# Two products of the rotary embedding on GpSimd instead of VectorE, with new orders of work, in a two-layer hybrid decoder

**Trace summary.** The page is one execution under the profiler, slowest core; times in us unless marked ns, Lnnn a source line. Parts: engine busy times, 40 slices in busy tenths (PEclk is TensorE's granted clock), DMA queues, the critical chain, the costliest instruction groups (busy, mean ns, idle before and its releaser), DMA issues. The chain is left out here.

```text
span 1913.1 us, 34237 instructions
## 1 busy us (share of the span) xinstructions
PE 1853.8 (97%) x12950; PEld 1676.2 (88%) x12950; DVE 1250.5 (65%) x1853; ACT 561.1 (29%) x1723; POOL 1063.0 (56%) x1080
## 2 busy tenths in 40 slices
PE   7999999989999999999999999999899999999999
PEld 7999888878999999999999997887677778888887
DVE  6998988866664433433478988998776544444443
ACT  3135575525312210101021246555253122010100
POOL 3655243142667666666666562532537777667664
PEclk9999999989999999999999999999999999999999
DMA  4221011011322222223222211110114222222231
GB/s 173 88 89 67 23 67 46 23 66 45 134 88 88 89 88 88 90 90 118 105 97 88 89 67 45 67 45 23 67 45 153 90 88 88 96 102 88 88 109 66
DMA packets 23869, 156.36 MB, mean 82 GB/s; under 512 B 2896, under 2 KB 3280, under 8 KB 6096
## 3 DMA queue, kind: packets, MB, share of 16 engines
q1 hardware_dynamic: 21744, 147.01, 21.6%
q10 hardware_dynamic: 2016, 7.86, 1.1%
HBM read 150.59 MB, written 4.26 MB: 81 GB/s over the span
## 5 line engine op out<-in xcount | busy, mean ns | idle before, releaser
L599 PE MATMUL psum<-u,w_hi 128*128 128x264 f32 (+1 forms) x4480 | 914.8, 316 | 29.5 <-DMA identb<-identb 12.3
L599 PEld LDWEIGHTS psum<-u,w_hi 128*128 128x128 f32 x4480 | 681.0, 190 | 85.4 <-issue 15.9
L513 POOL TENSOR_TENSOR w_lo<-w_raw,w_hi 128x512 fp32r<-128x512 f32 x440 | 629.0, 1460 | 9.2
L599 PE MATMUL psum<-u,w_lo 128*128 128x264 f32 (+1 forms) x2240 | 567.0, 314 | 0.0
L599 PEld LDWEIGHTS psum<-u,w_lo 128*128 128x128 f32 x2240 | 369.9, 190 | 25.2
L520 POOL TENSOR_TENSOR w_lo<-w_raw,w_hi 128x128 fp32r<-128x128 f32 x384 | 189.5, 534 | 318.3 <-DVE raw L1156 154.8
L659 PE MATMUL psum<-w_hi,u 128*128 128x256 f32 (+1 forms) x1856 | 337.9, 284 | 1.8 <-POOL w_lo L520 1.7
L458 DVE SCALAR_TENSOR_TENSOR psum<-xg,pvec,psum 128x512 f32<-128x512 f32 x440 | 300.3, 750 | 4.2 <-DVE xg L1315 2.2
L510 POOL TENSOR_TENSOR tick<-ones 128x1 f32<-128x1 f32 x110 | 23.4, 213 | 501.5 <-PE psum L599 501.5
L659 PEld LDWEIGHTS psum<-w_hi,u 128*128 128x128 f32 (+1 forms) x1856 | 265.7, 173 | 10.4 <-POOL w_lo L520 2.0
L659 PE MATMUL psum<-w_lo,u 128*128 128x256 f32 (+1 forms) x928 | 260.4, 281 | 0.0
(11 more groups left out here) (183 smaller groups left out, 1981.8 us busy)
## 6 DMA issues: line engine op xcount, KB each, us to landing
w_raw<-w_slabs SPq DMA_DIRECT2D x136, 1024.0 KB, 4.8
h<-x_t SPq DMA_DIRECT2D x4, 528.0 KB, 7.6
h<-x_t ACTq DMA_DIRECT2D x1, 2112.0 KB, 8.3
h_spill<-h ACTq DMA_DIRECT2D x8, 264.0 KB, 2.0
h<-h_spill ACTq DMA_DIRECT2D x1, 2112.0 KB, 8.4
out<-h SPq DMA_DIRECT2D x8, 256.0 KB, 2.0
rows<-rows ACTq DMA_DIRECT2D x2, 512.0 KB, 3.8
pvec<-pvecs ACTq DMA_DIRECT2D x2, 156.5 KB, 3.2
```

What stands on the lines that cost most here:

```text
L513: last = nc.gpsimd.tensor_tensor(w_lo[:, b, c:c + SLAB // 4], w_raw[:, b, c:c + SLAB // 4], w_hi[:, b, c:c + SLAB // 4], ALU.subtract)
L599: last = nc.tensor.matmul(psum[:, 2 * slot + j, 0:n], w[:, b, cut], src[:, part, kc, at0:at0 + n], start=(kc == 0 and m == 0), stop=(kc == ...
```

**Starting point.**

| | before |
|---|---|
| time, median of 3 (lowest to highest) | 1924.57 us (1914.97 to 1925.75) |
| the profiled execution: time, span | 1914.97 us, 1913.1 us |
| TensorE matmul busy | 1853.8 us, 97% |
| VectorE busy | 1250.5 us, 65% |
| GpSimd busy | 1063.0 us, 56% |
| ScalarE busy | 561.1 us, 29% |
| granted TensorE clock, mean | 0.992 of full speed |

**Reference program.**

```python
def rms_norm(t, g, eps=NORM_EPS):
    t32 = t.astype(jnp.float32)
    y = t32 * lax.rsqrt(jnp.mean(t32 * t32, axis=-1, keepdims=True) + eps)
    return (y * g.astype(jnp.float32)).astype(t.dtype)

def apply_rope(t, cos, sin):
    t1, t2 = jnp.split(t32, 2, axis=-1)
    return jnp.concatenate([t1 * c - t2 * s, t2 * c + t1 * s], axis=-1).astype(t.dtype)

for l in range(DEPTH):
    u = rms_norm(h, norm_mix[l])
    glu_in, q, k, v, gates = jnp.split(u @ w_in[l], SPLITS, axis=-1)
    ...   # a: gated linear unit, causal depthwise convolution of 31 taps, layer norm, silu, w_pw
    q = apply_rope(rms_norm(q, q_norm[l]), cos, sin)
    k = apply_rope(rms_norm(k, k_norm[l]), cos, sin)
    o = diff_attention(q, k, v, lam)
    o = rms_norm(o, subln[l], SUBLN_EPS) * (1.0 - lam_init)
    merged = jax.nn.sigmoid(g_conv) * y_conv + jax.nn.sigmoid(g_attn) * o
    h = h + merged @ w_o[l]
    h = h + jnp.square(jax.nn.relu(rms_norm(h, norm_mlp[l]) @ w_up[l])) @ w_down[l]
```

**Patch.** The two half-width products of each rotation (the second half times sine into the first half of `rtmp`, and the first half times sine into its second half) go from VectorE to GpSimd, into a function `turn`, that is called ahead of the remainder of the slab. Two semaphores are added: `turned` (GpSimd to VectorE, rtmp is written) and `scaled` (VectorE to GpSimd, the norm's statistics and `q_scale` are done, ahead of the turn of k). GpSimd also waits for the rotation before (`roped`), since there is one `rtmp`. The strings of MATRIX_ORDER and VECTOR_ORDER are all new.

```diff
-MATRIX_ORDER = [{"first": "T< q T> T T T T< k0 T> s00 k1 T< e00 T> s01 e01 T T s02 e02 T T T< t00 s10 t01 e10 T> pv0 s11 T< e11 T> T< s12 y0 e12 T> T T< t10 t11 T>",
-     "mid": "pv- T T T q T k0 T s00 y- T< e00 T> T s01 k1 e01 T T s02 e02 T s10 T< t00 t01 T> e10 pv0 s11 T< e11 T> T< s12 y0 e12 T> T T< t10 t11 T>",
...
+MATRIX_ORDER = [{"first": "q T T T T k0 T s00 k1 e00 T s01 e01 T T< s02 T> e02 T T t00 s10 t01 e10 pv0 s11 e11 T T s12 T< e12 T> T< y0 T> T< t10 t11 T>",
+     "mid": "pv- T T T q T k0 T s00 T< k1 e00 T> T s01 e01 T T< s02 e02 T> T< y- T> s10 T< t00 T> T< t01 e10 T> pv0 s11 e11 T T s12 e12 y0 T t10 t11",
...
-VECTOR_ORDER = [{"zero": "32 rq 4",
-     "first": "2 stats 1 q rk 3 k0 2 m00 5 m01 3 k1 2 m02 4 c0 4 m10 1 rq 2 m11 sub0 m12 3 c1 6",
-     "mid": "2 stats 4 sub- rk q 3 k0 2 m00 6 m01 7 m02 k1 1 c0 1 m10 8 m11 sub0 m12 2 c1 rq 2",
...
+VECTOR_ORDER = [{"zero": "26 rq 5",
+     "first": "5 stats q 2 rk 2 k0 1 m00 2 m01 k1 4 m02 2 c0 3 m10 7 m11 1 sub0 1 m12 c1 1 rq 1",
+     "mid": "3 stats 2 sub- rk q 3 k0 2 m00 7 m01 1 k1 2 m02 c0 2 m10 rq 7 m11 3 sub0 m12 3 c1",
...
+            def turn(layer, pair, x):
+
+                b_read_wait(pool, b_before(layer, pair) + b_of(layer, "qk"[x]))
+                nth = (layer * 4 + pair) * 2 + x
+                if nth:
+
+                    pool.wait_ge(roped, nth)
+                x4 = raw[:, x].rearrange("p t (g d) -> p t g d", d=HD)
+                t4 = rtmp[:].rearrange("p t (g d) -> p t g d", d=HD)
+                H2 = HD // 2
+                nc.gpsimd.tensor_tensor(t4[:, :, :, 0:H2], x4[:, :, :, H2:HD], mid4(tabs[:, x, 1, :, 0:H2], 4), ALU.mult)
+                nc.gpsimd.tensor_tensor(t4[:, :, :, H2:HD], x4[:, :, :, 0:H2], mid4(tabs[:, x, 1, :, H2:HD], 4), ALU.mult).then_inc(turned, 1)
+
+            pool.wait_ge(const_ready, 1)
...
                             pool.wait_ge(p_ready, layer * HEADS + 2 * pair - 1)
+                        turn(layer, pair, 0)
                     elif x == 1:
+
+                        pool.wait_ge(scaled, layer * 4 + pair + 1)
+                        turn(layer, pair, 1)
 
                         pool.wait_ge(roped, (layer * 4 + pair) * 2 + 2)
...
-                chain.mark(V.tensor_scalar(q_scale[:].rearrange("p t g -> p (t g)"), nw_y[:, 0:G], SCALE, None, ALU.mult))
+                announce(dve, V.tensor_scalar(q_scale[:].rearrange("p t g -> p (t g)"), nw_y[:, 0:G], SCALE, None, ALU.mult), scaled, layer * 4 + pair + 1)
...
                 b_read_wait(dve, b_before(layer, pair) + b_of(layer, "qk"[x]))
+                dve.wait_ge(turned, nth + 1)
                 x4 = raw[:, x].rearrange("p t (g d) -> p t g d", d=HD)
-                t4 = rtmp[:].rearrange("p t (g d) -> p t g d", d=HD)
-                H2 = HD // 2
-                chain.mark(V.tensor_tensor(t4[:, :, :, 0:H2], x4[:, :, :, H2:HD], mid4(tabs[:, x, 1, :, 0:H2], 4), ALU.mult))
-                link(V.tensor_tensor(t4[:, :, :, H2:HD], x4[:, :, :, 0:H2], mid4(tabs[:, x, 1, :, H2:HD], 4), ALU.mult))
                 link(V.tensor_tensor(x4, x4, mid4(tabs[:, x, 0], 4), ALU.mult))
```

More of the change, by code:

```diff
@@ L368, in build @@
         silu_in, silu_hi, cact_ready = sem("silu_in"), sem("silu_hi"), sem("cact_ready")
-        roped, raw_clear = sem("roped"), sem("raw_clear")
+        roped, raw_clear, turned = sem("roped"), sem("raw_clear"), sem("turned")
+        scaled = sem("scaled")
         qk_hi = sem("qk_hi")
```

**Forecast.** TensorE was taken as nearly full in attention, VectorE next, so VectorE's relief of 27.6 us could only cut TensorE's 35.8 idle us; about a third, 12 us, gave 1924.6 - 12 = 1913 us, range 1896 to 1930 us.

**Outcome.** Change in run time: +1.5%.

The changed kernel took 1950.77 us (median; 1945.01 to 1952.68), the kernel before in the same session 1922.6 us (1914.97 to 1925.75): a ratio of 1.0147, 95% interval [1.0109, 1.0185]. It is slower. In the two profiled executions the spans are 1945.5 and 1913.1 us, 32.4 us apart.

The account below looks back on a forecast made before the run.

Parts of the forecast that it names:

- The step that failed: Attention stages: new orders put taps and evictions where the k rope lengthens; about a third of TensorE's 35.8 idle us gained.
- The gain from relieving VectorE: Rope products leaving VectorE, 27.6 us, show only as less TensorE idle time in attention: about 12 us gained.
- this risk: Products on GpSimd can slow VectorE beside them: 512-column addition 1588 ns during weight splits, against 827 ns for 640 columns.
- The price on GpSimd: Rope products on GpSimd, scaled from its 1460 ns subtraction: about 1.8 us each, 3.65 us a pair, about 58 us for 16 pairs.
- That GpSimd had the time: GpSimd can take the products' about 58 us, as it waited 154.8 us for the k rope's end ahead of weight pieces.
- The way to a slower kernel: In each of 8 pairs TensorE waits the whole 3.65 us behind k's product: 29 us in all, 1954 us.
- TensorE's idle time was put mostly at the ends of attention: Most of the 35.8 us at the ends: 6.3 us from 340 to 400, 7.3 us from 1340 to 1400 us.
- the long waits of GpSimd ahead of its weight pieces: GpSimd's 154.8 us of waiting for the k rope's end, taken as time available for the products.

**Why the prediction was wrong.**

The forecast was 1913 us, within 1% or faster; the kernel took 1950.77 us, 1.5% slower (ratio 1.0147 [1.0109, 1.0185]).

The main cause is the new pair of orders, and not the products on GpSimd: the kernel before with only the new orders took 1949.69 us (ratio 1.0129), the changed kernel with before's orders 1921.75 us (ratio 0.9983 [0.9956, 1.0009]). With layer 1's orders put back alone it took 1931.02 us, with layer 0's alone 1937.9 us.

**The step that failed** is the one that let the new orders only fill gaps: it said that taps and evictions would take the place where the rotation had stood, and counted a third of TensorE's 35.8 idle us in the attention windows, 12 us, as gain. The orders got no price of their own, though they rewrite the place of every tile and every VectorE item. They cost about 27 to 29 us. In the trace, where changed kernel and kernel before are 32.4 us apart, this is 17.7 us of longer matmuls, with 75 instead of 31 us at half clock, and 14.7 us more idle time of TensorE. Two sources can be pointed at:

- VectorE instructions that TensorE waits for fall beside GpSimd's dense weight split. A six-column product (maxima times scale, ahead of the exponentials) took 6.24 us, and four passes of the combination of the two softmaxes 6.68 instead of 2.01 us; behind them TensorE waited 5.79 and 5.62 us. Both are there, at 6.69 us each, with the new orders alone. The six-column product is no mark of the new orders only: with the products moved and before's orders one took 6.30 us and TensorE waited 4.19 us, and the kernel was not slower. With before's strings in the gate stages alone the combination was as short as before and layer 1's gate stage 8.8 us shorter, but layer 0's gate stage grew by 11.6 us and the kernel took 1951.27 us.
- Small matmuls (transposes, pv) stand with no q, k, v tile between them, so that evictions of transposes are waited for (0.73 and 0.71 us in layer 0's first stage) and the clock falls to 1.2 GHz there. This is shown for one stage: with half tiles put between, the 28 matmuls of one pv took 4.74 instead of 8.35 us and the stage 66.5 instead of 72.0 us, but the next stage gave the time back (77.2 instead of 71.5 us), and the kernel took 1948.68 us.

That the orders cost this time is shown by the runs; how it divides between the two tables, between the two sources, and between waits and the clock that falls with them is not settled, as no repair of a single stage made the kernel faster beyond the spread. Only whole layers did.

**The gain from relieving VectorE** was forecast as 12 us and was 0 within the interval when the products moved alone. Of the 27.6 us taken off, 14.5 us came back as longer instructions on VectorE (busy 1237.4 against 1250.5 us), 7.5 us of them in the six-column product (12.1 against 4.6 us for 16), and 10.2 us became waiting for GpSimd. The prediction did name this risk, that GpSimd slows what VectorE does beside it, and put no price of it into the sum. It read the old products on VectorE as running while GpSimd waits; in the kernel before that holds for 11 of the 16 pairs (814 to 826 ns for each product), and in the other five GpSimd was busy throughout (817 to 918 ns for the first product, 1075 to 1086 ns for the second). The Trainium skill's page "GPSIMD Engine Reference", section "Key points", says that GpSimd shares its SBUF interfaces with VectorE and contends with VectorE instructions that have two SBUF inputs. The trace agrees: both instructions that grew (6.24 and 6.68 us) have two SBUF operands. The Trainium skill's page "Perfetto Trace Analysis", section "Optimizing Scalar/DVE Operations", warns that for this reason moving work between the two engines might not help; the ratio of 0.9983 for the move alone agrees.

**The price on GpSimd** was forecast as 1.8 us for one product from the 512-column subtraction; it was 1.55 and 1.58 us, a size that was a little too high. That GpSimd had the time was right: in the changed kernel it still waited 53.5 us for the end of the k rotation and 129.6 us for q's scale.

**The way to a slower kernel** that the prediction named, TensorE waiting 3.65 us per pair of heads behind the serial k product, 1954 us in sum, came near the measured time by chance: the road was another. TensorE's wait for the weight remainder fell from 11.1 to 2.9 us, and with the products moved alone there was no slowdown.

Three readings stood behind it. TensorE's idle time was put mostly at the ends of attention, where two windows have 13.6 of the 35.8 us, well under half. The windows were read for TensorE's idle time alone, while the clock column beside it (1.00 in the window from 160 to 220 us, 0.89 with the change) was itself something that the old order kept up. And the long waits of GpSimd ahead of its weight pieces were read as spare time, while a piece that starts elsewhere in the program can land beside a VectorE instruction that TensorE waits for.

**What to carry to other kernels.**

A change that moves work and also rewrites a tuned order is two changes; price them apart, and measure them apart first (here 0.9983 and 1.0129). On a TensorE that is 97% busy, look at what the order keeps between the small matmuls: in the stage tested here a missing tile cost once as a wait and again as a lower clock. Before freeing VectorE by GpSimd, look which short two-operand VectorE instruction feeds TensorE, and what GpSimd does at that moment; a repair inside one stage has to be timed over its neighbour too.

**What was not expected of the hardware.**

- A VectorE instruction on 128x6 values with both operands in SBUF lasted 6.24, 6.30 and 6.69 us (in the changed kernel, with the move alone and with the orders alone) beside an unbroken run of GpSimd two-operand pieces, against 0.17 us for its fastest. With the orders alone and in the changed kernel it ended within 0.03 us of the end of that run. With the move alone it ended 0.4 us behind it, where GpSimd had gone on at once with one more instruction. The runs here have nine such cases, and in each of them it ended 0.02 to 0.03 us after the GpSimd instruction that the first pause followed (0.08 us or longer), having stood beside 16 or 17 GpSimd instructions of 0.41 to 0.51 us each with no pause between them. The taps, which read one operand from PSUM, kept their 750 ns mean in the kernel before, in the changed kernel and with the move alone.
- The clock fell to 1.2 GHz at 196.6 us in the changed kernel after two waits of only 0.73 and 0.71 us among transposes and scores, and stayed there for 10.2 us; with half tiles in the same gaps it did not fall.
